# Up products of two output tiles inside the last ticks of attention, with the up stage's PSUM banks dealt anew

### What does this kernel compute?

```python
# block 1
merged = (g_a * (y_a.reshape(B, S, W_FOX) @ w_up_fox)
          + g_b * (y_b.reshape(B, S, W_SB) @ w_up_sb)
          + g_c * (y_c.reshape(B, S, W_DSA) @ w_up_dsa))
return merged @ w_out
...
# block 2
y_a = swa_attention(q_a, k_a, v_a, sinks) @ w_o_swa
y_b = moba_attention(q_b, k_b, v_b) @ w_o_moba
mixed = jax.nn.sigmoid(gate_a) * y_a + jax.nn.sigmoid(gate_b) * y_b
x = x + gt1[:, None, :] * (mixed @ w_out)
```

### What was edited?

The products of f = 0 and f = 1 with y tiles that are finished early are put into the ticks behind the last one with scores: in block 1 the first five tiles of f = 0 and of f = 1, in block 2 the first four of each and then tiles 4 and 5 of f = 0. They stand ahead of that tick's turning and value product. The rest of f = 0 and f = 1 is done where it was. The banks of the eight f go from 4, 6, 0, 2, 4, 6, 0, 2 to 0, 2, 4, 6, 0, 4, 2, 0, and an f that takes over a bank waits until the f that had it is merged: before, f = 4 to 7 wait for 1, 2, 3, 4 merges, now for 1, 3, 2, 5.

```diff
--- before.py
+++ after.py
@@ -51,7 +51,9 @@
 SLOTS2 = PROJ2 + GATE2 + UP2 + OUT + [(8, 8)] * FF2
 assert len(SLOTS1) % 2 == 0 and len(SLOTS2) % 2 == 0
 
-UP_BANKS = (4, 6, 0, 2)
+UP_BANK = (0, 2, 4, 6, 0, 4, 2, 0)
+UP_AFTER = (0, 0, 0, 0, 1, 3, 2, 5)
+UP_EARLY = {1: ((0, 0, 5), (1, 0, 5)), 2: ((0, 0, 4), (1, 0, 4), (0, 4, 6))}
 SLOTS, TURN_LAG = 4, 3
 QK_EARLY, QK_LATE = 6, 6
 FILL1, FILL_SLOTS1 = FF1 + 6, 10
@@ -1076,8 +1078,9 @@
                                   stop=True, skip_group_check=True)
                 m.then_inc(now().pv_ready, 1)
 
-            def ticks(l, blk, items, gates, walk):
-
+            def ticks(l, blk, items, gates, walk, up_walk, tiles, branches):
+
+                state["up_at"], state["y_waited"] = [0] * KD, 0
                 pe.wait_ge(now().proj_copied, 13 if blk == 1 else 8)
                 for tick in range(len(items) + TURN_LAG + 1):
                     if tick == 1:
@@ -1088,32 +1091,42 @@
                         pe.wait_ge(now().proj_copied, 10)
                     if tick < len(items) and items[tick]:
                         item_scores(blk, items, tick)
+                    if 0 < tick - len(items) <= len(UP_EARLY[blk]):
+                        f, i0, i1 = UP_EARLY[blk][tick - len(items) - 1]
+                        if f == 0:
+                            pe.wait_ge(now().gate_copied, QK_LATE + 24 if blk == 1 else 16)
+                        else:
+                            pe.wait_ge(now().scores_taken, count_upto(items, len(items) - 1, lambda k: k in HEADS))
+                        up_tiles(l, blk, items, up_walk, tiles, branches, f, i0, i1)
                     item_turn(blk, items, tick - TURN_LAG)
                     item_values(blk, items, tick - TURN_LAG - 1)
 
+            def up_tiles(l, blk, items, up_walk, tiles, branches, f, i0, i1):
+
+                parts = [tile for tile, _ in y_groups(items)]
+                per = tiles // branches
+                assert state["up_at"][f] == i0
+                state["up_at"][f] = i1
+                for i in range(i0, i1):
+                    tile = up_walk.tiles[f * tiles + i]
+                    enter(l, blk, tile)
+                    if parts.index(i) + 1 > state["y_waited"]:
+                        state["y_waited"] = parts.index(i) + 1
+                        pe.wait_ge(now().ylo_ready, state["y_waited"])
+                    hi, lo = weight(tile)
+                    br = i // per
+                    bank = UP_BANK[f] + br // 2
+                    m = mm3(ps[:, bank, (br % 2) * SEQ:(br % 2 + 1) * SEQ], hi, lo, y_high[blk][i][:, :], y_low[blk][i][:, :],
+                            i % per == 0, i % per == per - 1)
+                    finish(m, i == tiles - 1, tile)
+
             def up_and_out(l, blk, items, up_walk, tiles, branches, out_n0):
 
-                parts = [tile for tile, _ in y_groups(items)]
-                parts_waited = 0
                 for f in range(KD):
 
-                    if f == 2:
-                        pe.wait_ge(now().gate_copied, QK_LATE + 24 if blk == 1 else 16)
-                    if f >= 4:
-                        pe.wait_ge(now().up_taken, f - 3)
-                    per = tiles // branches
-                    for i in range(tiles):
-                        tile = up_walk.tiles[f * tiles + i]
-                        enter(l, blk, tile)
-                        if f == 0 and parts.index(i) + 1 > parts_waited:
-                            parts_waited = parts.index(i) + 1
-                            pe.wait_ge(now().ylo_ready, parts_waited)
-                        hi, lo = weight(tile)
-                        br = i // per
-                        bank = UP_BANKS[f % 4] + br // 2
-                        m = mm3(ps[:, bank, (br % 2) * SEQ:(br % 2 + 1) * SEQ], hi, lo, y_high[blk][i][:, :], y_low[blk][i][:, :],
-                                i % per == 0, i % per == per - 1)
-                        finish(m, i == tiles - 1, tile)
+                    if UP_AFTER[f]:
+                        pe.wait_ge(now().up_taken, UP_AFTER[f])
+                    up_tiles(l, blk, items, up_walk, tiles, branches, f, state["up_at"][f], tiles)
 
                 pe.wait_ge(now().up_taken, KD - 2)
                 kt_ = 0
@@ -1158,7 +1171,8 @@
                         project_rows(l, 1, FF1, 2, 0)
                         project_turned(l, 1, Walk(SLOTS1, FF1 + 4, 2, KD, 4), QK_EARLY, 8)
                         pe.wait_ge(params_in[layer_at[0] % 2], 16 * (layer_at[0] // 2 + 1))
-                        ticks(l, 1, schedule1(), QK_LATE + 24, Walk(SLOTS1, FILL1, FILL_SLOTS1, KD, 0))
+                        ticks(l, 1, schedule1(), QK_LATE + 24, Walk(SLOTS1, FILL1, FILL_SLOTS1, KD, 0),
+                              Walk(SLOTS1, FF1 + 16, 3, YT1, 0), YT1, 3)
                         up_and_out(l, 1, schedule1(), Walk(SLOTS1, FF1 + 16, 3, YT1, 0), YT1, 3, FF1 + 19)
                         norm(before=4)
                         feed_forward(l, 1, FF1 + 22, FF1, 2)
@@ -1167,7 +1181,7 @@
                         norm(ada, before=26 if l else 20, behind=2)
                         ada = None
                         project_rows(l, 2, 0, 3, 0)
-                        ticks(l, 2, schedule2(), 16, Walk(SLOTS2, 6, 6, KD, 0))
+                        ticks(l, 2, schedule2(), 16, Walk(SLOTS2, 6, 6, KD, 0), Walk(SLOTS2, 12, 3, YT2, 0), YT2, 2)
                         up_and_out(l, 2, schedule2(), Walk(SLOTS2, 12, 3, YT2, 0), YT2, 2, 15)
                         norm(before=8, behind=1)
                         feed_forward(l, 2, 18, FF2, 1)
@@ -2192,7 +2206,7 @@
                     sem_, val = walk.mark[f]
                     dve.wait_ge({"a": now().used[0], "b": now().used[1], "g": now().group_done}[sem_], val)
                     dve.wait_ge(now().gates_ready, f + 1)
-                    bank = UP_BANKS[f % 4]
+                    bank = UP_BANK[f]
                     if f:
                         dve.wait_ge(now().merged_sum, f)
                     if f > 1:
```

### What does the profiler show before the change?

One profiled execution on the slowest core, in us unless ns is written; L12 is line 12 of the kernel. 1 busy time (PEld: TensorE's weight loads), 2 busy tenths in 40 slices (PEclk: granted clock), 3 DMA queues, 4 the chain that ended last, 5 costly groups with the idle time before them and its releaser, 6 DMA issues.

```text
span 1953.5 us, 32284 instructions
## 1 busy us (share of the span) xinstructions
PE 1907.6 (98%) x11724; PEld 1677.9 (86%) x11724; DVE 1517.8 (78%) x2633; ACT 1018.0 (52%) x1561; POOL 147.9 (8%) x197
## 2 busy tenths in 40 slices
PE   8999999999999999999999999989999999999998
PEld 7888899988888888899888888888788888887887
DVE  8987677679888998667689888885777778668776
ACT  6445555654455445555654445466544455664443
POOL 0000001100000000000200000032000000500000
PEclk9999999999999999999999999999999999999999
DMA  8885434348775876444257873642455555235553
GB/s 316 298 281 196 181 130 148 143 176 298 285 254 179 292 284 216 183 151 160 101 204 263 287 268 130 210 144 106 151 194 188 187 193 193 97 134 173 186 189 138
DMA packets 78725, 386.35 MB, mean 198 GB/s; under 512 B 9584, under 2 KB 9760, under 8 KB 57504
## 3 DMA queue, kind: packets, MB, share of 16 engines
q1 hardware_dynamic: 67536, 329.26, 46.3%
q0 software_dynamic: 11088, 55.72, 8.8%
HBM read 383.84 MB, written 1.10 MB: 197 GB/s over the span
## 4 chain that ended last, share of the span: by engine, by line
PE 83%; DVE 11%; ACT 2%; issue 2%; POOL 1%; DMA 0%; SPq 0%; DVEq 0%; ACTq 0%
PE psum L767 20%; PE psum L673 15%; PE psum L674 15%; PE psum L675 15%; PE psum L772 11%; DVE weights_low_a L1617 2%; DVE weights_low_b L1617 1%; PE psum L1072 1%; DVE merge_terms L2200 1%; PE psum L1043 1%; PE psum L977 1%; ACT weights_high_a L1211 1%; PE psum L968 1%; POOL scores_two L603 1%; DVE h_high_low L1743 1%
## 5 line engine op out<-in xcount | busy, mean ns | idle before, releaser
L1617 DVE TENSOR_TENSOR weights_low_a<-raw_a,weights_high_a 128x2048 fp32r<-128x2048 f32 (+1 forms) x231 | 458.2, 1984 | 96.6 <-ACT weights_high_a L1211 94.3
L767 PE MATMUL psum<-h_high_low,weights_high_a 128*128 128x512 f32 x1760 | 422.3, 389 | 1.5 <-DVE weights_low_a L1617 1.5
L1211 ACT ACTIVATE weights_high_a<-raw_a 128x2048 fp32r<-128x2048 f32 (+1 forms) x231 | 384.2, 1663 | 63.8 <-PE psum L675 49.1
L767 PEld LDWEIGHTS psum<-h_high_low,weights_high_a 128*128 128x128 f32 x1760 | 329.9, 188 | 71.1 <-DVE weights_low_a L1617 2.7
L1617 DVE TENSOR_TENSOR weights_low_b<-raw_b,weights_high_b 128x1024 fp32r<-128x1024 f32 x224 | 273.7, 1223 | 47.7 <-ACT weights_high_b L1211 47.1
L1211 ACT ACTIVATE weights_high_b<-raw_b 128x1024 fp32r<-128x1024 f32 x224 | 235.3, 1053 | 91.2 <-PE psum L675 91.2
L1308 ACT ACTIVATE up_low_products<-psum 128x512 f32<-128x512 f32 (+1 forms) x146 | 74.0, 507 | 368.3 <-PE psum L772 362.7
L772 PEld LDWEIGHTS psum<-h_high_low,weights_low_a 128*128 128x128 f32 x1760 | 229.6, 191 | 10.9
L673 PE MATMUL psum<-weights_high_b,gated_high 128*128 128x512 f32 x608 | 238.4, 392 | 0.0
L674 PE MATMUL psum<-weights_low_b,gated_high 128*128 128x512 f32 x608 | 238.3, 392 | 0.0
L675 PE MATMUL psum<-weights_high_b,gated_low 128*128 128x512 f32 x608 | 236.5, 389 | 0.0
(11 more groups left out here) (334 smaller groups left out, 3224.7 us busy)
## 6 DMA issues: line engine op xcount, KB each, us to landing
ada_weights<-in_w_ada POOLq DMA_DIRECT2D x64, 768.0 KB, 5.7
raw_a<-in_w_ffn_b_a SPq DMA_DIRECT2D x44, 1024.0 KB, 6.9
raw_a<-in_w_ffn_a_a SPq DMA_DIRECT2D x43, 1024.0 KB, 7.1
raw_a<-in_w_ffn_a SPq DMA_DIRECT2D x64, 512.0 KB, 4.1
raw_b<-in_w_ffn_b SPq DMA_DIRECT2D x64, 512.0 KB, 3.3
raw_a<-in_w_proj_a SPq DMA_DIRECT2D x28, 1024.0 KB, 5.6
raw_a<-in_w_gate_a SPq DMA_DIRECT2D x26, 1024.0 KB, 4.9
raw_b<-in_w_ffn_a_b SPq DMA_DIRECT2D x44, 512.0 KB, 3.7
```

What stands on the lines that cost most here:

```text
L767: pe.matmul(ps[:, gates * p + m, :], whi[0][:, p, c:c + P], hboth[:, k, :, :].rearrange("p a b -> p (a b)"), start=k == 0, stop=False, ski ...
L1211: act.activation(whi[kind][:, p, 0:width], raw[kind][:, p, 0:width], ACT.Copy).then_inc(now().hi_ready[kind], 1)
L1617: dve.tensor_tensor(wlo[kind][:, p, 0:width], raw[kind][:, p, 0:width], whi[kind][:, p, 0:width].bitcast(F32), ALU.subtract).then_inc(lo_r ...
```

### What were the times without the change?

| what | value |
|---|---|
| time, median of 3 (lowest, highest) | 1955.83 us (1954.46, 1956.78) |
| profiled execution: time, span | 1955.44 us, 1953.5 us |
| TensorE (PE) busy, share of the span | 1907.6 us, 98% |
| VectorE (DVE) busy | 1517.8 us, 78% |
| ScalarE (ACT) busy | 1018.0 us, 52% |
| up stage of block 1, first layer: 72 weight tiles | 371.2 to 397.0 us, TensorE busy in all of it |

### What was expected?

The prediction took TensorE as the bound. Losses of 2.1 us in each layer of block 1 and a small net loss in block 2, together 4.3 + 0.2 = 4.5 us, gave 1960.3 us, range 1957.8 to 1962.3.

### Did it help?

Run time stayed within half a per cent, up by 0.33%.

The changed kernel takes 1961.67 us (median of 7 runs, 1961.18 to 1962.89), the kernel before 1954.46 us beside it (7 runs, 1953.59 to 1956.78). The ratio is 1.0033, with a 95% interval of 1.0023 to 1.0043: slower by 0.33%, about 6.5 us (the two medians are 7.2 us apart). The profiled span goes from 1953.5 to 1960.0 us.

The account below looks back on a forecast made before the run.

Parts of the forecast that it names:

- the direction: Whole kernel: slower by over 0.2%, chance 0.60; within 0.2%, 0.36; faster by over 0.2%, 0.04.
- the tiles hide little in block 1: Last ticks of attention, block 1: ten early tiles, 3.6 us of work, fill almost no TensorE waits, 0.2 us per layer.
- the chain slips with the product by about 3.4 us: Block 1: last value product starts about 3.4 us later, and with it y tile, table load, tanh, weight splits and merges.
- the low weights then stop f = 2: Up stage, block 1: low weights ready at 979.2 us instead of 975.8 stop f = 2, inside the same 2.1 us loss.
- a merge stops f = 5: Up stage, block 1: f = 5 waits for the third merge, at 987.2 us instead of starting at 985.1; loss 2.1 us.
- the loss per layer of block 1: Block 1: 2.1 us lost in each layer, set at f = 5 in the up stage; nothing behind absorbs it.
- the bank deal: Up stage: the new deal lets f = 5 start after the third merge instead of the second; part of the 2.1 us loss.
- a last value product later by 1.2 to 1.8 us: Attention's end, block 2: early tiles fill the 0.94 and 0.67 us waits, yet the product slips by 1.2 to 1.8 us.
- a loss of 0.4 us and a gain of 0.2 us: Block 2: by the same sum as for block 1, its two layers lose 0.4 us and gain 0.2 us.

Follow-up runs that it names:

- the first four experiments: Against the changed kernel: no early tiles, 1955.60 us; early tiles in block 2 only, 1955.32; half in block 1, 1958.88; first split ahead in block 1, 1956.90.

### Why was the prediction right?

**The main cause.** The loss is the delay of the last value product of attention in block 1. The ten early weight tiles (five each of the output tiles f = 0 and f = 1) stand ahead of it on TensorE and put it off by 3.27 us (second layer), and the work of ScalarE and VectorE behind it goes with it: last y tile, table load, tanh, split of the second up weights into high and low part, merges, split of the out weights. From that product to the end of the low split of the out weights' third part it took 34.87 us before and 34.89 us after, and the layer ended 3.30 us later; the first layer lost 3.26 us. With half the tiles the product was 1.83 us late and the layer lost 1.81 us. With early tiles in block 2 alone the kernel took 1955.32 us, beside 1955.37 us of the kernel before. With all tiles kept, and only the split of the second up weights taken out of the chain to a place where it held nothing up, the chain was 3.65 us shorter and the kernel took 1954.28 us, beside 1955.25 us. So it is the chain, and not the early tiles themselves.

**Right: the direction, and the mechanism.** It was forecast that the tiles hide little in block 1, that the chain slips with the product by about 3.4 us, that in the up stage the low weights then stop f = 2, and that a merge stops f = 5, whose bank it frees. Measured: a slip of 3.27 us, a wait of 1.57 us at f = 2 and one of 0.23 us at f = 5. The up stage ended 2.07 us later in each layer (397.06 to 399.62 us with an entry 0.49 us late, 994.92 to 1000.65 us with one 3.66 us late); 2.1 us was forecast.

**Wrong size: the loss per layer of block 1.** The sum stopped at the end of the up stage, 2.1 us a layer, and held only that nothing behind it absorbs the loss. Something behind added to it: in the out stage the third part of the weights waited another 1.18 us for its low split. This split was ready at 1003.15 us before the change and its first matmul began at 1003.21 us, so this chain had no slack to give. The term should have been the full 3.3 us, 6.6 us for both layers and not 4.3 us. (Twice 2.1 us is 4.2 us, and for the start of f = 5 before the change 969.0 + 45 x 0.36 is 985.2 us where the sum has 985.1; both are rounding, and the trace has it at 985.14 us.) The time, 1961.67 us, lies 1.4 us above the predicted 1960.3 us and inside the range, 1957.8 to 1962.3 us. That it lies so near is in part luck: the forecast added 4.5 us to 1955.83 us, while the kernel before took 1954.46 us beside the changed one, and the loss was 6.5 to 7.2 us.

**Named as part of the cause, and not one by itself: the bank deal.** The loss was put down to f = 5, which has to wait for three merges in the new deal. With the deal alone the kernel took 1955.60 us beside 1955.37 us. In the changed kernel 0.23 us of waiting at f = 5 hang on a merge. The early tiles were not run with the old deal, so its share there is not shown; little is left for it, as the layer lost 3.30 us and its chain was 3.27 us late.

**Block 2.** Forecast were a last value product later by 1.2 to 1.8 us, and for the two layers a loss of 0.4 us and a gain of 0.2 us. That product was 1.87 us later in the second layer (1724.14 - 1715.74 us after the same earlier product, against 1716.30 - 1709.77 us before). The traces show 0.53 us lost in the second layer and 0.95 us gained in the first; the gain is a half clock of the kernel before, told below, and without it both lose about 0.5 us. The waits that the tiles filled came back in each layer as 0.38 us for the last y tile, 0.7 us for low weights and 0.29 us for a merge.

**Why a late start was not made up.** In the chain, VectorE goes from the first low split of the up stage to that of the out weights' third part with no listed wait above 0.48 us, and none of them is for TensorE, before as after; so a TensorE that is ahead does not make it shorter. ScalarE and VectorE take their work in program order. In the run whose low split stood ahead of a reciprocal of 0.16 us, the reciprocal began only as the split ended (split 968.74 us and 2.29 us long, reciprocal 970.95 us), and TensorE waited 1.06 us for what hung on it. The Trainium skill, page "Perfetto Trace Analysis", section "Tensor Engine Instruction (MATMUL, LD_WEIGHTS)", calls both engines strict FIFO; the trace agrees. One link of the chain is the table load of 1.28 us, in every layer. The Trainium skill, page "ScalarE: Activation LUTs", section "What ACT_TABLE_LOAD costs", gives 1283 ns for it, which agrees, and about 1380 ns of draining on top; here the tanh begins at 977.77 us, 1.29 us after the load's start at 976.48 us, so none of the draining shows behind it.

### What carries over to other kernels?

Before work is put into a bottleneck engine's gaps, look at what the next instruction on that engine releases: here ten tiles saved 0.34 us of waits in a layer of block 1 and delayed by 3.27 us a chain on two other engines that was already just in time. Follow such a chain to the end of everything that hangs on it, not to its first consumer, and compare when each product was ready with when it was used; a list without waits does not mean slack (here the split was ready at 1003.15 us, and its matmul began at 1003.21 us). Work that needs nothing from the late result, such as a weight split, can be taken out of the chain, but behind whatever in the same queue another engine waits for: ahead of a short reciprocal it cost 1.06 us a layer.

### What did the runs show of the hardware that was not expected?

TensorE worked at half clock for a short stretch in one of the seven traces, that of the kernel before. Stretches of the kernel before, first layer of block 2 (start and end, length, busy time and instructions of PE, PEld, DVE, ACT, POOL, then granted clock, DMA share, GB/s):

```profile
1343.00:1345.00 2.00, 0.55 (x3) 0.31 (x3) 0.42 (x1) 0.88 (x2) 0.87 (x1) 1.00 0.00 0
1345.00:1346.00 1.00, 0.86 (x4) 0.58 (x6) 0.00 (x0) 0.00 (x0) 0.00 (x0) 0.50 0.00 0
1346.00:1347.00 1.00, 1.00 (x7) 0.65 (x4) 0.00 (x0) 0.27 (x1) 0.00 (x0) 0.50 0.00 0
1347.00:1348.00 1.00, 1.00 (x6) 1.00 (x6) 0.42 (x1) 0.98 (x2) 0.00 (x0) 0.50 0.00 0
1348.00:1350.00 2.00, 2.00 (x17) 2.00 (x16) 0.00 (x0) 1.99 (x3) 0.00 (x0) 0.90 0.04 8
```

Timeline of TensorE, the same place:

```profile
1343.92 0.55 PE L1043 MATMUL psum<-constants,scores_two 128*128 128x128 f32 x3 [0.94 <-POOL scores_two L603]
1345.14 1.12 PE L1072 MATMUL psum<-probs_turned_two,tokens_two 128*64 128x256 f32 x4 [0.67 <-ACT probs_turned_two L1454]
```

Behind the two waits of 0.94 and 0.67 us ahead of the last value product the granted clock was 0.50, which is 1.2 GHz of 2.4, and four matmuls of that product took 1.12 us; in the second layer, behind the same two waits, the clock was 1.00 and the four took 0.65 us. From the last value product to the end of the up stage the first layer took 1370.47 - 1345.14 = 25.33 us and the second 1740.16 - 1716.30 = 23.86 us, so the half clock cost 1.5 us. Neither the changed kernel nor the run with the bank deal alone shows it in this place, although the latter has the same waits. That is why the first layer of block 2 seems to gain: without the 1.5 us it would lose about 0.5 us, like the second. The Trainium skill, page "TensorE: Matmul & The Clock Gate", section "What's actually happening", lists a state of 1.2 GHz for an engine that was idle; the trace agrees that the clock fell behind idle time, and shows that the same waits do not always bring it.

The clocks of all runs point the same way. The mean granted clock was 0.998 in 27 of 54 runs that have these waits (44 of the kernel before, beside the experiments, and 10 of the bank deal alone), and in none of the 47 runs whose early tiles fill them. On the chip of the first four experiments the kernel before took 1955.93 us at 0.998 (median of 14 runs) and 1954.14 us at 1.000 (7 runs). Where in these runs the clock fell is not recorded. This would explain, though no run isolates it, why early tiles in block 2 alone seem free: their kernel, at 1955.32 us, is 1.2 us slower than the kernel before at full clock, about what its two layers lose, 0.5 us each, and as fast as the median of all its runs.
